# Five projections of the mix stage: float32 matmuls on the weights as loaded in place of three matmuls on hi and lo parts

## The diff under test

The 20 units become kind "pe". TensorE reads the raw slot with one float32 matmul for each k (the trace shows one such matmul as two records, as for `g`), on activations that are kept whole: `own`, `cv` and the two turned buffers, now float32. The hi and lo parts of these weights and activations, their copies and subtractions and their semaphores are gone. A raw slot is now free when TensorE has read it, not when it is split. Line numbers shift: the new matmul is L258, `three` is L247 to L249, the split L195, the load L162, `modulate` L1202, L1205 and L1206, the g matmul L1347.

```diff
         if name == "x":
             plan += [((name, n), a["token_pairs"][n % 5], "split")]
         else:
-            plan += [((name, n), a[dram[name]][n], "pe" if name in ("g", "v") else "shared")]
+            plan += [((name, n), a[dram[name]][n], "pe")]
...
-def project_unit(nc, pe, stream, n, out, x_hi, x_lo, cols, half):
-
-    for e in range(2):
-        stream.wait_parts(pe, n, e)
-        w_hi, w_lo = stream.parts(n, e, 2)
-        for j in range(2):
-            k = 4 * half + 2 * e + j
-            last = three(nc, out, (x_hi[:, k, cols], x_lo[:, k, cols]), (w_hi[:, j, :], w_lo[:, j, :]), k == 0, k == KT - 1)
-        last.then_inc(stream.used, 1)
+def project_unit(nc, pe, stream, n, out, x, half):
+
+    stream.wait_loaded(pe, n)
+    w = stream.whole(n, KT // 2)
+    for j in range(KT // 2):
+        k = half * (KT // 2) + j
+        last = nc.tensor.matmul(out, x[:, k, :], w[:, j, :], start=(k == 0), stop=(k == KT - 1))
+    last.then_inc(stream.pe_read, 1)
...
-            s.activation(own_hi[:], own[:, :, OWN], ACT.Copy).then_inc(own_high, 1)
...
-                    s.activation(t_hi[1], cv[:], ACT.Copy).then_inc(u_high, 1)
...
-                if (name, i) == ("g", 3):
-                    pool.wait_ge(own_high, 1)
-                    g.tensor_tensor(own_lo[:], own[:, :, OWN], f32(own_hi[:]), ALU.subtract).then_inc(own_low, 1)
...
-            def turned_low(name, half):
...
-                    x_hi, x_lo = {"ret": (t_hi[0], t_lo[0]), "conv": (t_hi[1], t_lo[1]), "out": (t_hi[1], t_lo[1])}.get(name, (own_hi, own_lo))
+                    x = {"ret": t_own[0], "conv": cv[:], "out": t_own[1]}.get(name, own[:, :, OWN])
```

More of the change, by code:

```diff
@@ L130, in is_split @@
     def is_split(self, n):
-        return self.kinds[n] in ("split", "shared", "both")
+        return self.kinds[n] in ("split", "both")
     def before(self, n, kinds):
@@ L136, in nth @@
     def nth(self, n):
-        return self.before(n, ("split", "shared", "both"))
+        return self.before(n, ("split", "both"))
     def lows(self, n, half):
-        both = self.before(n, ("split", "both")) + 2 * self.before(n, ("shared",))
-        if self.kinds[n] == "shared":
-            return [both + half + 1] * 2
+        both = self.before(n, ("split", "both"))
         return [both + 1, both + half]
@@ L162, in load @@
                 self.wait_split(sp, old)
-            if self.kinds[old] not in ("split", "shared"):
+            if self.kinds[old] not in ("split",):
                 self.wait_read(sp, old)
@@ L194, in split_low @@
         shares = [(which, slice(0, UNIT // 2))]
-        if self.kinds[n] == "shared":
-            shares = [(half, (slice(0, self.POOL_SHARE), slice(self.POOL_SHARE, UNIT // 2))[which]) for half in range(2)]
         for half, at in shares:
@@ L961, in mix @@
         z = [p.sb(f"mx_z{n}", [P, D]) for n in range(2)]
-        t_hi, t_lo = ([w[:, b, 0:KT, :] for b in range(2)] for w in (w_hi, w_lo))
+        t_own = [p.sb(f"mx_t{b}", [P, KT, P])[:] for b in range(2)]
         slot_of = {"yg": 0, "merged": 1}
         y, silu_g, gate_a, gate_b = (p.sb("mx_" + n, [P, D]) for n in ("y", "silu_g", "gate_a", "gate_b"))
-        own_hi, own_lo = (p.sb("mx_own_" + x, [P, KT, P], F32R) for x in ("hi", "lo"))
         padded, _, conv_cols, cv = branch
@@ L995, in mix @@
         w_high, w_low, z_read, z_ready = (p.sem("mx_" + s) for s in ("w_high", "w_low", "z_read", "z_ready"))
-        turned, t_high, t_low = p.sem("mx_turned"), p.sem("mx_t_high"), p.sem("mx_t_low")
+        turned, t_high = p.sem("mx_turned"), p.sem("mx_t_high")
         y_squared, y_gated = p.sem("mx_y_squared"), p.sem("mx_y_gated")
-        chan_ready, chan_done, centred, squared, scaled, silued, u_high, u_low = (
-            p.sem("mx_" + s) for s in ("chan_ready", "chan_done", "centred", "squared", "scaled", "silued", "u_high", "u_low"))
+        chan_ready, chan_done, centred, squared, scaled, silued = (
+            p.sem("mx_" + s) for s in ("chan_ready", "chan_done", "centred", "squared", "scaled", "silued"))
         merged_ready, o_squared, l_ready, l_squared, h2_ready = (
@@ L1073, in turned_high @@
                 t = turn_no[name]
-                hi = h2_t[:] if name == "h2" else t_hi[slot_of[name]]
+                hi = h2_t[:] if name == "h2" else t_own[slot_of[name]]
                 act.wait_ge(turned, 2 * t + half + 1)
@@ L1125, in _ @@
                     turned_values(3)
-                if (name, i) == ("v", 2):
-                    stream.wait_used(act, unit["x", 9])
-                    act.wait_ge(silued, KT)
-                    s.activation(t_hi[1], cv[:], ACT.Copy).then_inc(u_high, 1)
                 if (name, i) == ("v", 3):
@@ L1278, in _ @@
                 n += base
-                if (name, i) == ("out", 0):
-                    turned_low("merged", 1)
                 stream.split_low(v, dve, n + 2, 1)
@@ L1320, in _ @@
                     v.tensor_tensor(merged[:, half], merged[:, half], product[:, half], ALU.add).then_inc(merged_ready, 1)
-                if (name, i) == ("ret", 2):
-                    turned_low("merged", 0)
                 if (name, i) == ("out", 1):
@@ L1354, in turn @@
                         pe.wait_ge(t_high, 2 * t - 1 + half)
-                    if t > turn_no["yg"]:
-                        pe.wait_ge(t_low, 2 * (t - turn_no["yg"]) - 1 + half)
                     for c in range(4):
@@ L1421, in _ @@
                         wait_small(pe, f"{name}{i // 2}")
-                    x_hi, x_lo = {"ret": (t_hi[0], t_lo[0]), "conv": (t_hi[1], t_lo[1]), "out": (t_hi[1], t_lo[1])}.get(name, (own_hi, own_lo))
-                    if (name, i) == ("ga", 0):
-                        pe.wait_ge(own_low, 1)
+                    x = {"ret": t_own[0], "conv": cv[:], "out": t_own[1]}.get(name, own[:, :, OWN])
                     if (name, i) == ("conv", 0):
-                        pe.wait_ge(u_low, 1)
+                        pe.wait_ge(silued, KT)
                     if (name, i) == ("ret", 0):
-                        pe.wait_ge(t_low, 2)
+                        pe.wait_ge(t_high, 2 * turn_no["yg"] + 2)
                     if name == "out" and i < 2:
-                        pe.wait_ge(t_low, 3 + i)
+                        pe.wait_ge(t_high, 2 * turn_no["merged"] + 1 + i)
                     if name == "g":
@@ L1433, in _ @@
                     else:
-                        project_unit(nc, pe, stream, n, bank_of(f"{name}{i // 2}")[:], x_hi, x_lo, slice(0, P), i % 2)
+                        project_unit(nc, pe, stream, n, bank_of(f"{name}{i // 2}")[:], x, i % 2)
                 if (name, i) == ("x", 0):
```

8 lines of the change are left out of this document (removed).

## The program it belongs to

```python
def _mixer(h, w_in, log_gamma, w_ret_o, ..., w_conv_o, w_out, ...):
    q, k, v, g_ret, glu_a, glu_b, gate_a, gate_b = split(h @ w_in)
    y = retention(q, k, v) normalised per head
    branch_a = (y * silu(g_ret)) @ w_ret_o
    u = silu(layer_norm(depthwise_conv(glu_a * sigmoid(glu_b))))
    branch_b = u @ w_conv_o
    merged = sigmoid(gate_a) * branch_a + sigmoid(gate_b) * branch_b
    return merged @ w_out
# then: lat += g1 * rms_norm(y); h = modulate(rms_norm(lat));
# peer: top 16 of 128x128 product keys for 8 heads, 128 experts a token gathered,
# lat += g2 * rms_norm(peer(h))
```

## Where the time went without the edit

| what | value |
|---|---|
| median of 3 runs | 929.36 us (929.29 to 929.62) |
| span of the profiled execution, slowest core (core 0) | 925.1 us; the profile gives it no other time |
| spans of the 8 cores | 910.7 to 925.1 us |
| TensorE busy in the span | 735.2 us (79%) |
| VectorE busy | 633.3 us (68%) |
| DMA | 243.26 MB, mean 263 GB/s |

### One profiled run, no edit

How to read it: one execution, slowest core, us unless ns; L and a number is a source line. 1 busy time by engine, 2 the same in 40 slices (tenths; PEclk the granted TensorE clock), 3 DMA queues, 4 the chain that set the end, 5 groups by cost and what they waited for, 6 DMA issues and landing times. The chain is left out here.

```text
span 925.1 us, 8281 instructions; the slowest of 8 cores (910.7 to 925.1 us)
## 1 busy us (share of the span) xinstructions
PE 735.2 (79%) x2700; PEld 462.3 (50%) x2700; DVE 633.3 (68%) x1401; ACT 230.0 (25%) x424; POOL 320.5 (35%) x246
## 2 busy tenths in 40 slices
PE   5768999999989789979887797949686665748664
PEld 0168888888866568757657743313232222213221
DVE  0084879898967986877858088576676858585544
ACT  0266312121213342566531111010101111010001
POOL 0023151634324761435524043525233332425310
PEclk9979999999998778878999777877879797979998
DMA  6965856565659764968936979999999999999993
GB/s 199 316 214 183 265 172 213 171 222 164 227 141 292 251 201 125 327 228 270 322 116 186 335 219 337 335 335 329 340 339 335 329 342 338 325 341 340 337 334 124
DMA packets 38343, 243.26 MB, mean 263 GB/s; under 512 B 6542, under 2 KB 6926, under 8 KB 10648
## 3 DMA queue, kind: packets, MB, share of 16 engines
q0 software_dynamic: 18432, 134.23, 43.2%
q1 hardware_dynamic: 18700, 103.24, 34.7%
q10 hardware_dynamic: 1168, 5.26, 1.7%
HBM read 242.14 MB, written 0.57 MB: 262 GB/s over the span
## 5 line engine op out<-in xcount | busy, mean ns | idle before, releaser
L1704 PE MATMUL pr_acc<-pr_row,pr_diagonal 128*128 128x512 f32 x512 | 272.0, 681 | 113.8 <-DVE pr_diagonal L1651 113.6
L1704 PEld LDWEIGHTS pr_acc<-pr_row,pr_diagonal 128*128 128x128 f32 x512 | 104.0, 214 | 281.3 <-DVE pr_diagonal L1651 171.7
L1570 POOL DMA_INDIRECT pr_row<-in_experts,pr_expert x128 | 140.6, 1098 | 275.7 <-PE pr_acc L1704 242.4
L1642 DVE SCALAR_TENSOR_TENSOR pr_row<-pr_row,h 128x1024 f32<-128x1024 f32 x128 | 156.6, 1224 | 85.3 <-DMA pr_row<-in_experts,pr_expert 85.0
L200 POOL TENSOR_TENSOR st_lo<-st_raw,st_hi 128x384 fp32r<-128x384 f32 (+1 forms) x44 | 84.7, 1932 | 89.0 <-ACT st_hi L188 88.7
L1551 ACT ACTIVATE pr_acts<-pr_dots 128x1 f32<-128x1 f32 x128 | 26.0, 203 | 313.9 <-DVE pr_row L1642 313.9
L1651 DVE TENSOR_SCALAR pr_diagonal<-ident,pr_acts,pr_gates 128x128 f32<-128x128 f32 x128 | 54.7, 428 | 59.7 <-ACT pr_acts L1551 59.3
L188 ACT ACTIVATE st_hi<-st_raw 128x1024 fp32r<-128x1024 f32 x58 | 59.5, 1053 | 83.2 <-DMA st_raw<-in_w_k 26.3
L200 DVE TENSOR_TENSOR st_lo<-st_raw,st_hi 128x640 fp32r<-128x640 f32 (+1 forms) x44 | 60.1, 1391 | 24.1 <-ACT st_hi L188 23.8
L586 DVE SCALAR_TENSOR_TENSOR conv<-padded,taps,conv 128x128 f32<-128x128 f32 x240 | 72.1, 377 | 0.2
L811 DVE SCALAR_TENSOR_TENSOR at_total<-st_raw,c_silu,at_total 128x512 f32<-128x512 f32 x56 | 57.6, 1028 | 2.0
(11 more groups left out here) (270 smaller groups left out, 1115.9 us busy)
## 6 DMA issues: line engine op xcount, KB each, us to landing
st_raw<-in_w_mod_late SPq DMA_DIRECT2D x16, 1024.0 KB, 7.7
st_raw<-in_token_pairs SPq DMA_DIRECT2D x10, 1024.0 KB, 12.6
st_raw<-in_w_mod SPq DMA_DIRECT2D x8, 1024.0 KB, 9.5
st_raw<-in_w_glu SPq DMA_DIRECT2D x8, 1024.0 KB, 6.0
n_x<-in_tokens SPq DMA_DIRECT2D x10, 512.0 KB, 12.2
st_raw<-in_w_query SPq DMA_DIRECT2D x5, 1024.0 KB, 6.5
st_raw<-in_w_q SPq DMA_DIRECT2D x4, 1024.0 KB, 18.1
st_raw<-in_w_k SPq DMA_DIRECT2D x4, 1024.0 KB, 7.2
```

The lines of the kernel that those rows point to most:

```text
L1570: nc.gpsimd.indirect_dma_start(rows[slot % RING], None, a["experts"], bass.IndirectOffsetOnAxis(ap=expert[:, slot:slot + 1], axis=0)).then ...
L1642: v.scalar_tensor_tensor(out=u, in0=u, scalar=1.0, in1=h2[:], op0=ALU.mult, op1=ALU.mult, accum_out=dots[:, slot:slot + 1]).then_inc(dotte ...
L1704: nc.tensor.matmul(acc[half][:], diagonal[slot % DIAGONALS][:], rows[slot % RING][:, D + half * HALF:D + (half + 1) * HALF], start=(slot = ...
```

## Measured

The edit saved 1.6% of the run time.

The change made the kernel faster: 919.47 us median of 4 runs (915.11 to 930.68) against 929.41 of before on the same chip; ratio 0.9843, 95% interval 0.9817 to 0.9869, so 12 to 17 us. The ratio leaves out two of the four runs, in which one die's clock was disturbed; the median has them in it.

The account below looks back on a forecast made before the run. The mix stage's length, set by TensorE's waits and clock, sets the DMA-bound peer stage's start. +12.6 us matmuls, -16.8 waits, -9.8 clock make -14.0: span 925.1 to 911.1, plus 4.3 gives 915.4 us; range 909 to 930.

Parts of the forecast that it names:

- The waits left: TensorE's idle time in the mix stage on core 2: 16.8 of 23.5 us go, 6.8 are left.
- The sum: Mix stage: +12.6 us for dearer matmuls, -16.8 for waits, -9.8 for clock regained, together -14.0 us.
- The price of a unit: Mix stage's 20 units: float32 costs 0.63 us more each at full clock, +12.6 us; 1.05 each at core 0's clock.
- The clock term: Mix stage on core 2: TensorE's clock lost after waits comes back, -9.8 us, at least 4.9, at most 11.3.
- Case F: The cores that decide run the mix stage at full clock: -14.0 us, 915.4 us; chance 0.45.
- case T: Core 0 decides, its mix stage at clock 0.79 to 437 us: -3.3 us, 926.1 us; chance 0.27.
- the 4.3 us between span and time: Whole kernel: the median stands 4.3 us above the span, added to 911.1 to give 915.4.
- The slower rival C: Clock stays at 0.81 to the mix stage's end, as TensorE no longer pauses: +3 us, about 932; chance 0.13.
- More than the sum, D: Core 0's peer stage, 12.3 us longer than core 5's, also loses 10 us: 905 us; chance 0.08.
- Loads and slots: Mix stage: raw slots freed later may delay loads in SyncE's queue; costed at nothing, upper bound 5 us.
- 1:1 into the end: The peer stage from first gather has its own length, so the mix stage's gain reaches the end in full.

Follow-up runs that it names:

- the run without VectorE's share: Kernel before, with VectorE's 640 columns of the 20 units' subtractions left out and TensorE waiting for GpSimd's part alone: 934.70 us.
- The first experiment: Kernel after, with each of the 20 units as three fp32r matmuls on one kept tile, no splits, loads kept: 904.05 us.

## Review

### Why the prediction was right, and where it was not

**Where the gain comes from: right for the waits.** The waits left were forecast as 6.8 us and are 6.0; x5's second half 1.7 (1.6), the channel sums 1.3 (1.4), `padded` 1.6 (1.5), the release of x5 1.5 (0.8). By the run without VectorE's share the cause is VectorE's queue, and by the half with ga, gb and conv alone the net gain stands there: in ret and out the two forms came out within 0.5 us of each other, since their splits cost what the cheaper matmuls save. The sum has no such division by place; it only takes all waits together.

**The price of a unit: right.** The records of L258 start 0.43 us apart, as forecast (0.428). The first experiment gives 0.60 a unit against the 0.63, with 2.1 us of new waits in it.

**The clock term: too small.** I took 9.8 of at most 11.3 us as regained. On full-clock cores PEclk is 1.00 over the whole stretch, so all of it came back. With 0.8 fewer waits, and 0.5 that I can't place, the stretch fell by 16.8 us on core 2 (141.1 to 124.3), not by 14.0.

**Which cores decide: wrong.** This is the step that failed. Case F let cores at full clock end last; in the profiled execution cores 4 and 5 do, at 0.86 and 0.85 in the stretch, which is case T. T's own size was near: -3.3 us forecast (its terms add up to -3.1), about -4.3 measured (139.9 before on core 4, at 0.93, and 140.1 on core 0, at 0.83; 135.7 after on core 4). But T put it on core 0, with its longer peer stage, and so at 926. The slow pair was on die 1 this time, whose peer stage takes 420.7 us and not 428.8.

So the 915.4 stands near two of the runs (915.11 and 916.66) by luck, in three misses that cancel. The full-clock cores won 17.4 us and not 14.0 (core 2, the last of them, ended at 907.7, core 0 of the kernel before at 925.1). The core that did end last stood 7.2 us behind that, at 914.9, by its slow clock. And the 4.3 us between span and time were too much: in every run of these kernels whose spans are on record the time is 1.7 to 2.1 us above the slowest span (916.66 against 914.9), so by that the profiled execution of the kernel before was itself some 2.5 us faster than its timed runs. In spans the change won 10.2 us, not 14.0. The median of all four, 919.47, stands 4 us above the forecast: the other two took 922.28, with all of die 1 at 0.91 to 0.92, and 930.68, with both pairs of die 0 at 0.91. In that last one the slow cores were where T had put them, at 926. On the later chips, with slow cores on both dies and clocks that fall ahead of the mix stage, the same kernel won 4.4 and 4.0 us, near T's amount.

**The slower rival C: not seen.** It needed 0.81 to the end of the stage. Core 4 after, in two windows that meet at 430 us, columns as in the earlier trace rows:

```profile
331.00:430.00 99.00, 97.11 (x311) 63.94 (x310) 51.53 (x79) 32.96 (x52) 15.44 (x6) 0.81 0.67 211
430.00:467.00 37.00, 37.00 (x97) 17.18 (x96) 4.84 (x7) 3.06 (x7) 0.00 (x0) 0.97 0.95 322
```

TensorE is busy in the second without a gap, and the clock is back at 0.97, as on core 0 before (0.95). C asked for an unbroken load to hold the clock down, and it didn't; on three slow cores of the kernel after on the later chips the last 36 or 37 us of the stretch ran at 0.91 to 0.94. The Trainium skill (TensorE: Matmul & The Clock Gate, Part 1) budgets 13/16 of the clock for all-core dense matmuls and lets the limiter hold a whole die; the level agrees with the 0.81 of core 4, but cores 6 and 7 of the same die ran the stretch at 1.00.

**More than the sum, D: not where it counts.** From first gather to end core 0 took 427.3 us (428.8 before) and core 2 426.6 (427.1); cores 1 and 3 took 5.4 and 7.2 us less than before, but they don't end last.

**Loads and slots: right.** No L258 waited for a load, though on core 0 the DMA share rose from 0.73 to 0.79 and the pace from 242 to 257 GB/s.

**1:1 into the end: right on average, not core by core.** Over the eight cores the first gather came 14.6 us earlier and the end 15.3. On core 0 16.8 us became 18.3, on core 4 5.3 became 2.7, on core 3 17.9 became 25.1; in the first experiment cores took 414 to 423 us from first gather to end, whatever their start.

### What to carry to other kernels

A dearer instruction can be the cheaper choice where its cheap form needs another engine's queue: price the form by its pace, and its preparation by the waits at the place where it stands. In ga, gb and conv, beside VectorE's other work, the change won about 17 us net at full clock. In ret and out, where VectorE was busy for 5 of the last 37 us on core 4, it won next to nothing, and the mixed kernel, which keeps the splits in nine of the later units, won 2.7 us more. This stage was blind to TensorE's clock while waits set its length (140.1 us at 0.83, 141.1 at 0.92); once they were gone it followed the clock (124.3 at 1.00, 135.7 at 0.86), and the time of the chip was then mostly that of its slowest pair of cores. So look at which core ends last at which clock before the gain of one core is taken for the gain of the kernel.

### What the runs showed of the hardware that was not expected

Cores come in pairs with nearly the same clock (0 and 1, 2 and 3, and so on; in the profile after 0.912 and 0.916 beside 0.942 and 0.939), and which pairs are slow changes from run to run: cores 4 and 5 in three of the four runs after the change (6 and 7 too in one of them), cores 0 to 3 in the other.

Fp32r matmuls of 512 columns don't follow the clock in proportion: they start 0.2335 us apart at full clock and 0.262 at 0.81, a ratio of 0.89, while float32 records go from 0.428 to 0.525, 0.81. The three-matmul form therefore loses less on a slow core than the float32 form does: ga0 and ga1 took 12% more time there, g3's pace 23%. The Trainium skill's four passes for true FP32 (FP8 and Floating Point Precision, TensorE Precision Notes) would make it 4/3 of three fp32r matmuls, an estimate. The rows give that on the slow core, and 1.22 at full clock: by the clock alone 0.262 at 0.81 would be 0.213 at 1.00, and the fp32r matmuls take 0.2335. What holds them back there is not shown.
